# Scores of two differential-attention layers: stacked fp32r passes in place of row-tiled f32 pairs

## The chip, the cores and the metric

The kernel runs on one core of a Trainium2 chip, as one program of five instruction streams: TensorE (matmuls), VectorE, ScalarE, GpSimd and SyncE (here only a DMA queue). The metric is the device time of one execution in microseconds, lower is better.

## What is computed

A decoder of five layers on 512 tokens of width 1024. The first layer mixes a sparse and a dense attention. The other four have a mixer each (differential, stick-breaking, sliding window, differential) and a gated feed-forward network with a short convolution. The change touches the two differential mixers alone:

```
def diff_attention(h, w_qkv, lam, subln, rel_bias, lambda_init):
    qkv = h @ w_qkv                                  # q, k: 8 heads x 2 parts x 64; v: 8 heads x 128
    ...
    s = einsum('bqhjd,bkhjd->bhjqk', qb, k).astype(float32) * scale + bias
    s = where(dist >= 0, s, NEG)
    p = softmax(s, axis=-1)
    a = p[:, :, 0] - lam_full * p[:, :, 1]
    return einsum('bhqk,bkhe->bqhe', a.astype(v.dtype), v)
...
o = rmsnorm(o, subln) * (1.0 - lambda_init)
```

All is float32.

## The kernel before, in words

**Large matmuls.** Weights arrive in pieces of 128x2048 (1 MB) by DMA into raw. ScalarE copies a piece to whi in fp32r (split_hi, line 1270), which rounds it; GpSimd computes the rest, wlo = raw - whi, in four operations of 128x512 (line 1219). The activations lie likewise as xh and xl. Each product is three fp32r matmuls (three_passes, line 481): high by high, high by low, low by high. Three slots hold pieces.

**A diff mixer** (mix_diff, one function on each engine) has 12 pieces: q and k of one tile together, and after every second tile one of v. A tile is one head: its two parts j = 0, 1 lie in partitions 0 to 63 and 64 to 127 of qt (queries) and kt (keys), both [128, 512]. There are 8 tiles, t = 0 to 7. A projection half is a unit; VectorE takes unit after unit from PSUM into qt, kt or v (take_qk_v, lines 2135 and 2141), times the norm factor r.

**TensorE's order** is written by hand. The projections and the first part of the output projection are cut into quanta (about three matmuls of 512 columns), and work.fill(n) puts n of them between the attention's steps. STARTS gives for each tile the quantum at which its scores begin. A tile's turn on TensorE is: scores (score_pair for i = 0 to 3, with 128, 256, 384 and 512 keys, each a plain f32 matmul for each part, whose operands fill 64 rows and can run side by side, line 978; two quanta after each i), pv of the tile before (line 1022), six quanta, the sum of squares of the tile before (line 1028), more quanta, then the transposes of this tile's weights (turn, line 983), two quanta, next tile.

**The loop through the other engines**, in the order of each queue. VectorE: eight reductions of scores plus bias (line 2176), a unit, the output of the tile before out of PSUM (od, line 2187), its low part ol (line 2191), reciprocals, four scalings of e1 (line 2201), a unit, four combining passes over e (line 2206), ov from the sum of squares (line 2213), od times the norm (line 2216), a unit, next tile. ScalarE: the copy aT of the transposed weights (line 1541), oh (line 1545), eight exps (line 1526), the bias load of a later tile (a DMA, line 1513), the square (line 1557), Ln and Exp for the norm (lines 1562 and 1564), and between them, where HI_AT says, split_hi of coming pieces. Odd and even tiles differ in which unit is the last one that VectorE takes before the next scores: that of k of the next tile after an odd t, one of v after an even t (k is then taken ahead of the combining passes), and in where the splits lie.

Of the kernel before, what the change touches and what calls it, by code (L numbers as in the profile page):

```python
# [14 lines left out]
P = 128  # L15
# [131 lines left out]
def some_after(table, unit, first=0):  # L147
# [18 lines left out]

STARTS = {"diff": (24, 47, 70, 92, 115, 139, 163, 184), "stick": (24, 46, 68, 91, 115, 139, 163, 181),
          "window": (30, 44, 60, 68, 76, 84, 92, 100)}
# [12 lines left out]
def plan_stages():  # L181
# [12 lines left out]
    def mix(mixer):  # L194
        n = len(PIECES_OF[mixer])
        t = {"piece": n, "pu_ready": 2 * n, "pu_taken": 2 * n, "su_ready": 8 * TILES, "su_taken": 8 * TILES,
             "r_turned": 1, "rtok_ready": 1, "pv_done": TILES, "oh_ready": TILES, "ol_ready": TILES}
        heads = TILES if mixer == "diff" else 2 * TILES
        t.update({"turned": heads, "at_ready": heads})
        if mixer == "diff":  # L200
            t.update(exped=64, rl_ready=8, c1_ready=8, e1_scaled=32, normed=32, o_taken=8, osq_ready=8, osum_done=8,
                     ov_ready=8, oln_ready=8, ors_ready=8, on_ready=8)
# [90 lines left out]
class Memory:  # L293
# [3 lines left out]
    def __init__(self, nc, ctx):  # L297
# [118 lines left out]

        self.e = [[self.at(f"e{i}{j}", [P, PACKED], o + 49152 + 10240 * i + 5120 * j) for j in range(2)]
                  for i in range(2)]
        self.aT = [self.at(f"aT{i}", [P, PACKED], o + 69632 + 5120 * i) for i in range(2)]
        self.toep = [self.at(f"toep{i}", [P, 2, S], o + 79872 + 4096 * i) for i in range(2)]  # L420
# [64 lines left out]
def tensor_program(pe, m, st, plan):  # L485
# [482 lines left out]
    def score_pair(b, t, i, qs, ks, lo, n):  # L968


        for j in range(2):
# [3 lines left out]
            else:  # L975
# [28 lines left out]
    def mix_diff(b, nb, ob):  # L1004
# [24 lines left out]
        for t in range(TILES):  # L1029
            work.fill_to(starts[t])  # L1030
            pe.wait_ge(m["pu_taken"], b.at("pu_taken", K_UNIT[t] + 1))
            for i in range(TT):
                score_pair(b, t, i, m.qt[t % 2], m.kt[t % 2], 0, CAUSAL_W[i])
# [152 lines left out]
def pool_program(pool, m, st, n_pieces):  # L1186
# [11 lines left out]
    def norm_queries(k, half):  # L1198


        x = (rearranged(m.q_b, "p h t c -> p (h t) c"), rearranged(m.q_a, "p t f (h c) -> p (t f h) c", c=A_DIM))[k]
        part = x[:, 16 * half:16 * half + 16]
        pool.wait_ge(m["q_rotated"], k + 1)
        pool.tensor_tensor(part, part, m.q_norm[:, k, 16 * half:16 * half + 16].unsqueeze(2).broadcast_to(
            [P, 16, part.shape[2]]), ALU.mult).then_inc(m["q_normed"], 1)
    between = {st["heads"].at("piece", 1): [(0, 0)], st["heads"].at("piece", 2): [(0, 1)],
               b.at("piece", 0): [(1, 0), (1, 1)]}
    for p in range(1, n_pieces):
# [53 lines left out]
def scalar_program(act, m, d, st, plan, n_pieces, out):  # L1262
# [257 lines left out]
    def tile_exps(b, t, i, e, widths, offs):  # L1520


        for j in range(2):
# [3 lines left out]
                           accum_out=m.lsum[:, t % 2, j, i:i + 1]).then_inc(m["exped"], 1)  # L1527

    def mix_diff(b, layer):
        scale = 1.0 - lambda_init(layer)  # L1530
        act.wait_ge(m["bias_stored"], 32)
        load_bias(0)
        load_bias(1)
        split_hi(b, 2)
        for t in range(TILES + 2):
            hi_at(b, "diff", t, 0)
            if 1 <= t < TILES + 1:
                act.wait_ge(m["turned"], b.at("turned", t))
# [13 lines left out]
            if 1 <= t < TILES + 1:  # L1552
# [180 lines left out]
def vector_program(dve, m, st, plan):  # L1733
# [409 lines left out]

    def take_qk_v(b, unit, factor):


        g, n = divmod(unit, 6)
        if unit >= TILES * 3:
            return
        if n == 4 and g == 0:  # L2150
            take_rtok(b)
        if n >= 4:
            take_v(b, unit, m.v[g % 2], n - 4)
        elif n % 2 == 0:
            take_feature(b, unit, m.qt[n // 2], factor)
        else:
            take_feature(b, unit, m.kt[n // 2], 1.0)

    def mix_diff(b, layer):
# [3 lines left out]
        def block(t, j, i):  # L2163
            return m.e[t % 2][j][:, BLOCK_OFF[i]:BLOCK_OFF[i] + CAUSAL_W[i]]
        take_qk_v(b, 0, -0.125)
        take_qk_v(b, 1, -0.125)
        for t in range(TILES + 2):
            if t < TILES:
# [10 lines left out]
                if t == TILES - 1:  # L2179
                    take_qk_v(b, 3 * t + 1, -0.125)  # L2180
                take_qk_v(b, 3 * t + 2, -0.125)
            if 1 <= t < TILES + 1:
# [10 lines left out]
            if t < TILES:  # L2193
# [9 lines left out]
                take_qk_v(b, 3 * t + 3, -0.125)  # L2203
                for i in range(TT):
# [13 lines left out]
            if t < TILES - 2:  # L2218
                take_qk_v(b, 3 * t + 4, -0.125)

# [449 lines left out]
```

## Time and profile before

| | us |
|---|---|
| three timed runs | 2693.04, 2695.01, 2697.74 (median 2695.01) |
| span of the profiled execution | 2693.6 |
| TensorE busy | 2653.5 (99%) |
| VectorE, ScalarE, GpSimd busy | 1460.7, 1122.8, 1167.0 |

No time of the profiled execution outside its span is given; the span lies within the timed runs. Matmuls are pipelined, so a row's duration holds some latency: what one costs is the distance between starts. The diff layers' scores lie at 376 to 551 us and at 2100 to 2275 us; the two stretches are alike.

### The profile page before, as it was taken

The page shows a single profiled execution, that of the slowest core. Times are in us where ns is not written, and L with a number is a line of the kernel's source. Part 1 is how long each engine was busy: PE and PEld are TensorE (multiplying, and loading weights), DVE is VectorE, ACT ScalarE, POOL GpSimd, SP SyncE. Part 2 cuts the span into 40 slices and gives each one's busy share as a digit, 9 for nine tenths or more (in the row PEclk, how much of TensorE's full clock was granted, in tenths as well). Part 3 has the DMA queues.
Part 4 walks back from the last instruction along what each step waited for, and adds up shares of the span by engine and source line. Part 5 has one row for each costly group of instructions (what it writes and reads, how often), then busy time and mean ns, then how long its engine had stood idle before and what let it go on. Part 6 is the DMA issues. An engine that isn't in the chain of part 4 may idle for free.

```text
span 2693.6 us, 32187 instructions
## 1 busy us (share of the span) xinstructions
PE 2653.5 (99%) x12935; PEld 2126.5 (79%) x12935; DVE 1460.7 (54%) x2615; ACT 1122.8 (42%) x1521; POOL 1167.0 (43%) x880
## 2 busy tenths in 40 slices
PE   8999999999999999999999999999999999999998
PEld 7787677778888877778888876888888777888887
DVE  5888556657554145657554145575522565575522
ACT  4544544444333236653333236443333344443332
POOL 3454443335445532335445541354455332454453
PEclk9999999999999999999999999999999999999999
DMA  4224032222223221112223331222233222222232
GB/s 164 79 94 172 1 133 86 70 73 96 106 96 110 104 88 63 63 65 98 104 94 110 109 110 48 79 94 98 106 109 110 94 87 71 94 94 94 94 122 81
DMA packets 46597, 253.44 MB, mean 94 GB/s; under 512 B 4528, under 2 KB 11200, under 8 KB 18928
## 3 DMA queue, kind: packets, MB, share of 16 engines
q1 hardware_dynamic: 35376, 231.92, 24.3%
q10 hardware_dynamic: 11072, 19.47, 2.2%
q8 instruction: 102, 1.67, 0.2%
q14 instruction: 47, 0.39, 0.0%
HBM read 249.21 MB, written 10.55 MB: 96 GB/s over the span
## 4 chain that ended last, share of the span: by engine, by line
PE 92%; DVE 4%; ACT 2%; POOL 1%; issue 1%; DMA 0%; SPq 0%; DVEq 0%; ACTq 0%
PE ring L481 79%; PE ring L978 3%; PE turn L983 2%; PE turn L481 1%; PE out L1022 1%; POOL wlo L1219 1%; PE ring L776 1%; PE ring L645 1%; PE out L792 1%; DVE sp L2238 1%; PE out L1028 0%; DVE e L2206 0%; PE out L1110 0%; ACT whi L1270 0%; DVE z L2241 0%
## 5 line engine op out<-in xcount | busy, mean ns | idle before, releaser
L1219 POOL TENSOR_TENSOR wlo<-raw,whi 128x512 fp32r<-128x512 f32 x840 | 1121.8, 1367 | 1456.9 <-ACT whi L1270 1456.8
L481 PE MATMUL ring<-xh,whi 128*128 128x512 f32 x1888 | 753.4, 399 | 9.3 <-DVE xl L1753 8.4
L481 PE MATMUL ring<-xh,wlo 128*128 128x512 f32 x1888 | 736.6, 390 | 0.0
L481 PE MATMUL ring<-xl,whi 128*128 128x512 f32 x1888 | 736.5, 390 | 0.0
L1270 ACT ACTIVATE whi<-raw 128x2048 fp32r<-128x2048 f32 x215 | 411.3, 1914 | 437.1 <-DMA raw<-in_pieces 421.8
L481 PEld LDWEIGHTS ring<-xh,whi 128*128 128x128 f32 x1888 | 354.9, 188 | 114.9 <-issue 41.1
L481 PEld LDWEIGHTS ring<-xh,wlo 128*128 128x128 f32 x1888 | 354.9, 188 | 75.3
L481 PEld LDWEIGHTS ring<-xl,whi 128*128 128x128 f32 x1888 | 355.2, 188 | 72.3 <-issue 3.4
L2391 DVE SCALAR_TENSOR_TENSOR taps<-u,conv,taps 128x511 f32<-128x511 f32 (+1 forms) x344 | 295.7, 905 | 17.3 <-ACT taps L1695 14.8
L2405 DVE TENSOR_TENSOR u<-ring,r 128x512 f32<-128x512 f32 x168 | 114.4, 687 | 299.7 <-PE ring L481 299.7
L481 PE MATMUL ring<-hh,whi 128*128 128x512 f32 (+1 forms) x693 | 265.3, 383 | 0.0
L481 PE MATMUL ring<-hl,whi 128*128 128x512 f32 (+1 forms) x693 | 265.1, 383 | 0.0
L481 PE MATMUL ring<-hh,wlo 128*128 128x512 f32 (+1 forms) x693 | 265.1, 383 | 0.0
L1695 ACT ACTIVATE taps<-u,conv 128x512 f32<-128x512 f32 x172 | 137.9, 809 | 304.5 <-DVE u L2405 304.5
L2379 DVE TENSOR_TENSOR h<-ring,h 128x512 f32<-128x512 f32 x64 | 44.1, 689 | 317.8 <-PE ring L861 277.2
L481 PE MATMUL ring<-whi,xh 128*128 128x256 f32 (+1 forms) x576 | 180.9, 314 | 0.8 <-POOL wlo L1219 0.8
L481 PE MATMUL ring<-wlo,xh 128*128 128x256 f32 (+1 forms) x576 | 172.9, 300 | 0.0
L481 PE MATMUL ring<-whi,xl 128*128 128x256 f32 (+1 forms) x576 | 172.8, 300 | 0.0
L481 PEld LDWEIGHTS ring<-hh,wlo 128*128 128x128 f32 x693 | 130.2, 188 | 25.5
L481 PEld LDWEIGHTS ring<-hh,whi 128*128 128x128 f32 x693 | 130.2, 188 | 25.4
L481 PEld LDWEIGHTS ring<-hl,whi 128*128 128x128 f32 x693 | 130.2, 188 | 25.4
L1698 ACT ACTIVATE taps<-taps 128x512 f32<-128x512 f32 x88 | 55.7, 633 | 172.3 <-DVE taps L2391 172.3
(304 smaller groups left out, 3423.0 us busy)
## 6 DMA issues: line engine op xcount, KB each, us to landing
raw<-in_pieces SPq DMA_DIRECT2D x215, 1024.0 KB, 4.8
toep<-diag_store ACTq DMA_DIRECT2D x16, 512.0 KB, 3.6
diag_store<-diag_row ACTq DMA_DIRECT2D x1, 5120.0 KB, 25.6
band_store<-band_row ACTq DMA_DIRECT2D x1, 3072.0 KB, 33.1
h<-in_x SPq DMA_DIRECT2D x4, 512.0 KB, 6.3
wbias<-band_store ACTq DMA_DIRECT2D x4, 512.0 KB, 7.2
raw<-in_pieces SPq DMA_DIRECT2D x4, 256.0 KB, 6.4
result<-h SPq DMA_DIRECT2D x2, 512.0 KB, 3.0
```

Of the source, the lines that this page charges most:

```text
L481: ins = pe.matmul(out, stationary, moving, start=first and n == 0, stop=last and n == 2)
L645: ins = pe.matmul(out, x[:, tok], weights[slot][:, w], start=begins, stop=ends)
L776: pe.matmul(bank(("score", p, j, i))[:, 0:n], q[:, i * P:(i + 1) * P], k[:, 0:n], start=True, stop=True).then_inc(m["unit_ready"], 1)
L978: pe.matmul(m.ring[2 + j][:, 0:n], qs[part, i * P:(i + 1) * P], ks[part, lo:lo + n], start=True, stop=True).then_inc(m["su_ready"], 1)
L983: ins = pe.transpose(m.turn[:, to:to + P], src[:, at:at + P], m.ident[:])
L1219: ins = pool.tensor_tensor(m.wlo[slot][:, part], m.raw[slot][:, part], m.whi[slot][:, part].bitcast(F32), ALU.subtract)
L1270: act.activation(m.whi[p % SLOTS][:], m.raw[p % SLOTS][:], ACT.Copy).then_inc(m["hi_done"], 1)
L1695: act.activation(taps[g][:], m.u[g][:], ACT.Identity, scale=cols[:, 4 * g + 2:4 * g + 3], bias=cols[:, 4 * g + 3:4 * g + 4]).then_inc(m["t ...
L1698: act.activation(taps[0][0:rows, :], taps[0][0:rows, :], ACT.Silu).then_inc(m["silu"], 1)
L2379: dve.tensor_tensor(m.h[:, k, :], ring(b, k)[:], m.h[:, k, :], ALU.add).then_inc(m["unit_taken"], 1)
L2391: dve.scalar_tensor_tensor(y[:, shift:S], m.u[g][:, 0:S - shift], cols[:, tap:tap + 1], y[:, shift:S], ALU.mult, ALU.add).then_inc(m[signa ...
L2405: dve.tensor_tensor(m.u[g][:], ring(b, 2 * t + g)[:], m.r[:], ALU.mult).then_inc(m["unit_taken"], 1)
```

## The change

Every query and key tile gets a high part (fp32r) and a low part (the rest). In the new q2[:, j, 0] both partition halves hold the high part of q of head part j, in q2[:, j, 1] both hold its low part. k2[j] holds the high part of k in the half of its own j and the low part in the other half. One matmul over all 128 rows of q2[:, j, 0] with k2[j] thus gives high by high plus high by low, one of q2[:, j, 1] low by high plus low by low. Four fp32r matmuls of full height replace two f32 matmuls of half height.

To prepare them: ScalarE copies the high parts (queries_high, keys_high, two operations each); GpSimd subtracts for the queries (queries_low, two operations, the second after the first); VectorE subtracts for the keys straight into the other half (keys_low, two operations); two DMAs of 256 KB from ScalarE's queue copy the query parts to the other partition half (double_queries). TensorE waits for both DMAs and for keys_low before a tile's scores. To make room, aT and the second e buffer are single now. STARTS of the diff mixers is later. In the diff, queries_low runs on GpSimd, after the low half of piece 1, 3, 5, 6, 8, 9, 11 and 12 for the tiles in turn; double_queries and the first mix_diff are ScalarE's, keys_low and the second mix_diff VectorE's.

```
-STARTS = {"diff": (24, 47, 70, 92, 115, 139, 163, 184), ...
+STARTS = {"diff": (30, 50, 72, 95, 119, 141, 166, 185), ...
...
+            out, keys = m.ring[2 + j][:, 0:n], m.k2[j][:, lo:lo + n]
+            pe.matmul(out, m.q2[:, j, 0, i * P:(i + 1) * P], keys, start=True, stop=False)
+            pe.matmul(out, m.q2[:, j, 1, i * P:(i + 1) * P], keys, start=False, stop=True).then_inc(m["su_ready"], 1)
...
-            pe.wait_ge(m["pu_taken"], b.at("pu_taken", K_UNIT[t] + 1))
+            pe.wait_ge(m["q_doubled"], b.at("q_doubled", 32 * t + 32))
+            pe.wait_ge(m["k_low"], b.at("k_low", 2 * t + 2))
...
+    def queries_low(b, t):
+        pool.wait_ge(m["q_high"], b.at("q_high", 2 * t + 2))
+        for j in range(2):
+            half = slice(64 * j, 64 * j + 64)
+            if j:
+                pool.wait_ge(m["q_low"], b.at("q_low", 2 * t + 1))
+            pool.tensor_tensor(m.q2[half, j, 1, :], m.qt[t % 2][half, :], m.q2[half, j, 0, :].bitcast(F32),
+                               ALU.subtract).then_inc(m["q_low"], 1)
...
+    def double_queries(b, t):
+        act.wait_ge(m["q_low"], b.at("q_low", 2 * t + 2))
+        for j in range(2):
+            half, other = slice(64 * j, 64 * j + 64), slice(64 - 64 * j, 128 - 64 * j)
+            act.dma_start(m.q2[other, j, :, :].bitcast(F32),
+                          m.q2[half, j, :, :].bitcast(F32)).then_inc(m["q_doubled"], 16)
...
+    def keys_low(b, t):
+        dve.wait_ge(m["k_high"], b.at("k_high", 2 * t + 2))
+        for j in range(2):
+            half, other = slice(64 * j, 64 * j + 64), slice(64 - 64 * j, 128 - 64 * j)
+            dve.tensor_tensor(m.k2[j][other, :], m.kt[t % 2][half, :], m.k2[j][half, :].bitcast(F32),
+                              ALU.subtract).then_inc(m["k_low"], 1)
...
     def mix_diff(b, layer):
+        queries_high(b, 0)
+        keys_high(b, 0)
         split_hi(b, 2)
+        double_queries(b, 0)
...
             hi_at(b, "diff", t, 2)
+            if t + 1 < TILES:
+                queries_high(b, t + 1)
...
+            if t + 1 < TILES:
+                keys_high(b, t + 1)
+                double_queries(b, t + 1)
...
     def mix_diff(b, layer):
             if t < TILES - 2:
-                take_qk_v(b, 3 * t + 4, -0.125)
+                take_qk_v(b, 3 * t + 4, -0.125, True)
+            if t + 1 < TILES:
+                keys_low(b, t + 1)
```

ScalarE in step 3 of the first diff layer, before, from the square of tile 2 to the next tile's first copies:

```order
L1557 ACTIVATE sq_73<-od2_197 128x512 [waits osum_done,o_taken]
L1270 ACTIVATE whi0_55<-raw0_52 128x2048 [waits raw0]
L1562 ACTIVATE ov0_193<-ov0_193 128x512 [waits ov_ready]
L1564 ACTIVATE ov0_193<-ov0_193 128x512 [waits oln_ready]
L1541 ACTIVATE aT1_190<-turn 128x1280 [waits pv_done,turned]
L1545 ACTIVATE oh_177<-od2_197 128x512 [waits on_ready]
```

The same place after:

```order
L1620 ACTIVATE sq_73<-od2_198 128x512 [waits osum_done,o_taken]
L1308 ACTIVATE whi0_55<-raw0_52 128x2048 [waits raw0]
L1572 ACTIVATE q2_189<-qt0_179 64x512 [waits pu_taken]
L1572 ACTIVATE q2_189<-qt0_179 64x512
L1627 ACTIVATE ov0_194<-ov0_194 128x512 [waits ov_ready]
L1629 ACTIVATE ov0_194<-ov0_194 128x512 [waits oln_ready]
L1579 ACTIVATE k20_190<-kt0_181 64x512 [waits pu_taken]
L1579 ACTIVATE k21_191<-kt0_181 64x512
L1586 DMA q2_189<-q2_189 64x1024 [waits q_low]
L1586 DMA q2_189<-q2_189 64x1024
L1604 ACTIVATE aT<-turn 128x1280 [waits pv_done,turned]
```

The query copies stand ahead of Ln and Exp, the key copies and both DMAs behind them and ahead of the next tile's aT.

GpSimd after, from the queries of tile 3 to the piece behind those of tile 4 (before, the L1252 rows alone stood there, as L1219):

```order
L1233 TENSOR_TENSOR q2_189<-qt1_180,q2_189 64x512 [waits q_high,lo_done]
L1233 TENSOR_TENSOR q2_189<-qt1_180,q2_189 64x512 [waits q_low]
L1252 TENSOR_TENSOR wlo2_60<-raw2_54,whi2_57 128x512 [waits hi_done,q_low]
L1252 TENSOR_TENSOR wlo2_60<-raw2_54,whi2_57 128x512 x3
L1252 TENSOR_TENSOR wlo0_58<-raw0_52,whi0_55 128x512 [waits hi_done]
L1252 TENSOR_TENSOR wlo0_58<-raw0_52,whi0_55 128x512 x3
L1233 TENSOR_TENSOR q2_189<-qt0_179,q2_189 64x512 [waits q_high,lo_done]
L1233 TENSOR_TENSOR q2_189<-qt0_179,q2_189 64x512 [waits q_low]
L1252 TENSOR_TENSOR wlo1_59<-raw1_53,whi1_56 128x512 [waits hi_done,q_low]
```

The queries of tile 4 stand behind the low half of piece 8 and ahead of that of piece 9.

## Rows read from the trace of the kernel before

**Rows 1.** The page: busy time by engine, and the chain by engine.

```profile
PE 2653.5 (99%) x12935; PEld 2126.5 (79%) x12935; DVE 1460.7 (54%) x2615; ACT 1122.8 (42%) x1521; POOL 1167.0 (43%) x880
...
PE 92%; DVE 4%; ACT 2%; POOL 1%; issue 1%; DMA 0%; SPq 0%; DVEq 0%; ACTq 0%
```

**Rows 2.** Timeline of TensorE (start, us, engine, line, operation): first pair; 256 columns.

```profile
376.11 0.39 PE L481 MATMUL turn<-xh,wlo 128*128 128x512 f32 x1
376.43 0.49 PE L978 MATMUL ring<-kt,qt 64*128 64x128 f32 x4
...
377.18 0.39 PE L481 MATMUL turn<-xl,whi 128*128 128x512 f32 x1
377.41 0.40 PE L481 MATMUL turn<-xh,wlo 128*128 128x512 f32 x1
...
394.93 0.28 PE L481 MATMUL ring<-whi,xl 128*128 128x256 f32 x1
395.05 0.28 PE L481 MATMUL ring<-whi,xh 128*128 128x256 f32 x1
```

**Rows 3.** Timeline of TensorE: the widest pair of tile 0.

```profile
382.74 0.40 PE L481 MATMUL turn<-xh,wlo 128*128 128x512 f32 x1
383.07 1.13 PE L978 MATMUL ring<-kt,qt 64*128 64x512 f32 x4
...
384.46 0.39 PE L481 MATMUL turn<-xl,whi 128*128 128x512 f32 x1
```

**Rows 4.** Timeline of TensorE: score starts of tiles 3, 4, 5, 7, a pv.

```profile
445.93 0.49 PE L978 MATMUL ring<-kt,qt 64*128 64x128 f32 x4
...
455.88 2.39 PE L1022 MATMUL out<-aT,v 128*128 128x512 f32 x8 [0.51 <-DVE v L2135]
...
471.06 0.49 PE L978 MATMUL ring<-kt,qt 64*128 64x128 f32 x4 [0.52 <-DVE kt L2141]
...
495.80 0.49 PE L978 MATMUL ring<-kt,qt 64*128 64x128 f32 x4
...
543.89 0.49 PE L978 MATMUL ring<-kt,qt 64*128 64x128 f32 x4
```

**Rows 5.** Timelines of VectorE, ScalarE and GpSimd, step 3.

```profile
461.80 5.88 DVE L2206 SCALAR_TENSOR_TENSOR e<-e,rl,e 128x128 f32<-128x128 f32 x4
...
469.65 0.75 DVE L2216 SCALAR_TENSOR_TENSOR od<-od,cols,ov 128x512 f32<-128x512 f32 x1 [1.37 <-ACT ov L1564]
470.32 0.69 DVE L2141 SCALAR_TENSOR_TENSOR kt<-ring,r 128x512 f32<-128x512 f32 x1
...
468.31 0.64 ACT L1562 ACTIVATE ov<-ov 128x512 f32<-128x512 f32 x1 [6.84 <-DVE ov L2213]
...
461.55 5.57 POOL L1219 TENSOR_TENSOR wlo<-raw,whi 128x512 fp32r<-128x512 f32 x4 [9.45 <-ACT whi L1270]
```

**Rows 6.** Timeline of VectorE, end of step 4.

```profile
489.90 1.93 DVE L2206 SCALAR_TENSOR_TENSOR e<-e,rl,e 128x128 f32<-128x128 f32 x4
...
493.80 0.75 DVE L2216 SCALAR_TENSOR_TENSOR od<-od,cols,ov 128x512 f32<-128x512 f32 x1 [1.36 <-ACT ov L1564]
494.47 0.68 DVE L2135 TENSOR_TENSOR v<-ring,rtok 128x512 f32<-128x512 f32 x1
```

**Rows 7.** DMA issues: size of one in KB, median us to landing.

```profile
toep<-diag_store ACTq DMA_DIRECT2D x16, 512.0 KB, 3.6
...
result<-h ACTq DMA_DIRECT2D x1, 256.0 KB, 3.4
...
diag_row<-diag ACTq DMA_DIRECT2D x1, 40.0 KB, 1.7
```

**Rows 8.** Timeline of TensorE: its first matmuls.

```profile
8.45 0.77 PE L481 MATMUL ring<-xh,whi 128*128 128x512 f32 x1 [8.45 <-DVE xl L1753]
9.01 0.63 PE L481 MATMUL ring<-xl,whi 128*128 128x512 f32 x1
9.44 0.63 PE L481 MATMUL ring<-xh,wlo 128*128 128x512 f32 x1
```

More of the change, by code:

```diff
@@ L165 @@
 SUMS_AHEAD = 2
-STARTS = {"diff": (24, 47, 70, 92, 115, 139, 163, 184), "stick": (24, 46, 68, 91, 115, 139, 163, 181),
+STARTS = {"diff": (30, 50, 72, 95, 119, 141, 166, 185), "stick": (24, 46, 68, 91, 115, 139, 163, 181),
           "window": (30, 44, 60, 68, 76, 84, 92, 100)}
@@ L200, in mix @@
         if mixer == "diff":
+            t.update(q_high=16, q_low=16, k_high=16, k_low=16, q_doubled=8 * 32)
             t.update(exped=64, rl_ready=8, c1_ready=8, e1_scaled=32, normed=32, o_taken=8, osq_ready=8, osum_done=8,
@@ L415, in __init__ @@
         self.v = [self.at(f"v{i}", [P, TT, 256], o + 40960 + 4096 * i) for i in range(2)]
[L417 to L419 removed]
+        e_1 = self.at("e1", [P, PACKED], o + 59392)
+        self.e = [[self.at(f"e{i}0", [P, PACKED], o + 49152 + 5120 * i), e_1] for i in range(2)]
+        self.aT = self.at("aT", [P, PACKED], o + 64512)
+        self.q2 = self.at("q2", [P, 2, 2, S], o + 69632, F32R)
+        self.k2 = [self.at(f"k2{j}", [P, S], o + 14336 + 16384 * j, F32R) for j in range(2)]
         self.toep = [self.at(f"toep{i}", [P, 2, S], o + 79872 + 4096 * i) for i in range(2)]
@@ L1205, in norm_queries @@
             [P, 16, part.shape[2]]), ALU.mult).then_inc(m["q_normed"], 1)
+    def queries_low(b, t):
[6 more added lines that the diff above has]
+                               ALU.subtract).then_inc(m["q_low"], 1)
+    queries = {}
+    for l in range(N_LAYERS):
+        mb, at = st[f"mix{l}"], {"diff": (1, 3, 5, 6, 8, 9, 11, 12)}.get(MIXER[l], ())
+        queries.update({mb.at("piece", j): (mb, t) for t, j in enumerate(at)})
     between = {st["heads"].at("piece", 1): [(0, 0)], st["heads"].at("piece", 2): [(0, 1)],
@@ L1223, in pool_program @@
             norm_queries(k, half)
+        if p in queries:
+            mb, t = queries[p]
+            pool.wait_ge(m["lo_done"], p - sum(v < p for v in by_vector))
+            queries_low(mb, t)
+            pool.wait_ge(m["q_low"], mb.at("q_low", 2 * t + 2))
 def sync_program(sp, m, d, ends, finish):
@@ L1527, in tile_exps, with queries_high, keys_high @@
                            accum_out=m.lsum[:, t % 2, j, i:i + 1]).then_inc(m["exped"], 1)
+    def queries_high(b, t):
+        act.wait_ge(m["pu_taken"], b.at("pu_taken", K_UNIT[t]))
+        for j in range(2):
+            half = slice(64 * j, 64 * j + 64)
+            act.activation(m.q2[half, j, 0, :], m.qt[t % 2][half, :], ACT.Copy).then_inc(m["q_high"], 1)
+    def keys_high(b, t):
+        act.wait_ge(m["pu_taken"], b.at("pu_taken", K_UNIT[t] + 1))
+        for j in range(2):
+            half = slice(64 * j, 64 * j + 64)
+            act.activation(m.k2[j][half, :], m.kt[t % 2][half, :], ACT.Copy).then_inc(m["k_high"], 1)
+    def double_queries(b, t):
+        act.wait_ge(m["q_low"], b.at("q_low", 2 * t + 2))
+        for j in range(2):
+            half, other = slice(64 * j, 64 * j + 64), slice(64 - 64 * j, 128 - 64 * j)
+            act.dma_start(m.q2[other, j, :, :].bitcast(F32),
+                          m.q2[half, j, :, :].bitcast(F32)).then_inc(m["q_doubled"], 16)
     def mix_diff(b, layer):
@@ L2142, in take_feature, with take_qk_v @@
                                  ALU.mult).then_inc(m["pu_taken"], 1)
-    def take_qk_v(b, unit, factor):
+    def keys_low(b, t):
+        dve.wait_ge(m["k_high"], b.at("k_high", 2 * t + 2))
+        for j in range(2):
+            half, other = slice(64 * j, 64 * j + 64), slice(64 - 64 * j, 128 - 64 * j)
+            dve.tensor_tensor(m.k2[j][other, :], m.kt[t % 2][half, :], m.k2[j][half, :].bitcast(F32),
+                              ALU.subtract).then_inc(m["k_low"], 1)
+    def take_qk_v(b, unit, factor, stacked=False):
         g, n = divmod(unit, 6)
@@ L2154, in take_qk_v @@
         elif n % 2 == 0:
+            if stacked and g >= 1:
+                dve.wait_ge(m["q_low"], b.at("q_low", 4 * g + n - 2))
             take_feature(b, unit, m.qt[n // 2], factor)
@@ L2164, in block @@
             return m.e[t % 2][j][:, BLOCK_OFF[i]:BLOCK_OFF[i] + CAUSAL_W[i]]
-        take_qk_v(b, 0, -0.125)
-        take_qk_v(b, 1, -0.125)
+        take_qk_v(b, 0, -0.125, True)
+        take_qk_v(b, 1, -0.125, True)
+        keys_low(b, 0)
         for t in range(TILES + 2):
```

22 lines of the change are left out of this document (14 added, 8 removed).

## The prediction, made before the changed kernel was run

> **What bounds the kernel now.** I read the page first. TensorE is busy 99% of the span and holds 92% of the chain that ended last, VectorE 54% and 4% [rows 1]. So a microsecond of TensorE work is worth a microsecond only where nothing else is nearly late. I therefore went to the timeline of one diff layer and looked at each score start. The eight tiles begin from 376.43 to 543.89, seven intervals of 23.92 us on average [rows 2, 4]. At two of them TensorE has no more than a breath to spare: tile 4 begins at 471.06 after 0.52 us of idling for VectorE's kt [rows 4], whose write began at 470.32 [rows 5]; for tile 5 the last VectorE work of the step begins at 494.47 and lasts 0.68, and the scores begin at 495.80 [rows 4, 6]. The reader is to see two chains of equal length side by side: TensorE's own work, and the loop scores, exps, scaling, norm of the head before, next projection taken, scores. The change shortens the first and lengthens the second.
>
> **TensorE's part (removed and added).** The last fp32r matmul before the first pair starts at 376.11, the second one after it at 377.18. Two fp32r matmuls of 512 columns take 2 x 0.23 (377.18 to 377.41), so the 128-column pair occupies 1.07 - 0.46 = 0.61 us [rows 2]. The 512-column pair: 384.46 - 382.74 - 0.46 = 1.26 [rows 3]. The steps between are even, so 256 and 384 columns lie at 0.83 and 1.04: 3.74 us a tile. The new pairs are four fp32r matmuls over all rows. At 512 columns one costs 0.23, at 256 columns 0.12 [rows 2, 3], so at 384 it is 0.175. No fp32r matmul of 128 columns is in the trace: between half of 0.12 and the 0.21 of a plain f32 stream (each 128 columns more add 0.21 to a pair); I take 0.12, the nearest row, because a weight load goes with each. A tile: 4 x (0.12 + 0.12 + 0.175 + 0.23) = 2.58 us, a saving of 1.16 (0.8 to 1.4). For 16 tiles that is 18.6 us, if TensorE alone set the time.
>
> The TensorEngine Tiling page of the Trainium skill (section Theoretical Speedup) gives row tiling up to 2x for a contraction of 64 or less, and so speaks against this change. By that rule alone, with equal work per column, giving up the halves would cost about 1.7 us a tile, some 27 us in all. The rows decide otherwise: a plain f32 pair streams at 0.21 per 128 columns, and so do four fp32r matmuls (0.23 at 512 columns is one quarter of 0.92).
>
> **The loop (added waits).** I replay a step from its score start S. Shift first: the shorter scores bring all that hangs on them 1.1 us forward.
>
> Odd step, 3 to 4 (S = 445.93). Before: GpSimd computes the low half of piece 8 from 461.55 for 5.57 us, and VectorE's four passes over e, started at 461.80, last 5.88 us [rows 5]; the same four take 1.93 at 489.90 where GpSimd is idle [rows 6]. ov follows them at once (467.6), od starts at 469.65, kt at 470.32 [rows 5]. After: all this 1.1 earlier, so ov at S + 20.6. The low half of the queries (two GpSimd operations of 1.4, 5.57 / 4 each [rows 5]) is queued behind piece 8, S + 20.0 to 22.8, and od, with two operands in SBUF, stands in it: 0.3 more. kt is taken by S + 24.0. Now the new work in series. ScalarE's keys_high is two copies; one of 128x512 there is 0.64 [rows 5], 0.1 of which the next one covers, so 1.1: S + 25.2. Then two branches: VectorE's keys_low, two operations at 0.67 (469.65 to 470.32 [rows 5]), ends at 26.5; and the query DMAs, which stand behind keys_high in ScalarE's queue, are issued at 25.2 and must land.
>
> The DMA's price has no row of its kind. A 256 KB store from this queue lands in 3.4 us, a 512 KB load in 3.6, a 40 KB store in 1.7 [rows 7]. I take 2.8 for two of 256 KB between the memories of one core, and 1.7 to 3.6 for the range. The DMA: Bandwidth & Descriptors page of the Trainium skill (section Anatomy of one DMA) gives about 2.0 us fixed and 436 GB/s; an estimate from it for 512 KB is 3.2 us, which would add 0.4 to each step.
> So S to S is 28.0 in odd steps. TensorE itself is ready far earlier: 25.13 - 0.5 (its wait) - 0.5 (a wait for v, at 455.88) [rows 4] - 1.16, plus one quantum (24 in place of 23, 0.7) = 23.7. It would idle some 4.3 us.
>
> Even step, 4 to 5 (S = 471.06). GpSimd is busy early here, and the queries' low half follows to S + 19.1, over the start of the four passes; that eats the shift, and I leave them ending where they do now, with ov at S + 20.7 (489.90 + 1.93), od at 22.7 (493.80), v at 23.4 (494.47) [rows 6]. ScalarE does keys_high under od and v, to S + 23.9. keys_low ends at 24.1 + 1.2 = 25.3; the DMAs land at 23.9 + 2.8 = 26.7. S to S is 26.7 for steps 2, 4 and 6.
>
> Step 0 has no earlier head to normalise. What rules it is the queue of GpSimd (queries' low half to about S + 19.1), then the DMA: 21.9. Sum of the seven: 21.9 + 3 x 28.0 + 3 x 26.7 = 186.0 against 167.5 now [rows 2, 4]: 18.5 more.
>
> **Ahead of and behind the seven.** The first start moves from quantum 24 to 30 (4.2 us at 0.69), that is 376.43 to 380.6. ScalarE's queue gets queries_high and keys_high (until about 377.5, as q and k of tile 0 are taken only when r is ready, just ahead of 376.43) in front of the 1.9 us split of piece 2, and the first DMAs behind that, so they leave at 379.4 and land at 382.2: 5.8 late. Behind the last start one quantum less and 1.16 of scores: 1.9 less. The moves of STARTS change no amount of work.
>
> **At nothing:** the single aT (its copy waits for the pv of the tile before, done long ahead of the turn), the single e1 (VectorE and ScalarE go over it in order), the wait of a q take for q_low (two tiles old). GpSimd's queries wait for q_high with pieces queued behind them, and TensorE waits for those pieces: q_high is given before the piece ahead of it is finished in odd and even steps, so nothing is held; if ScalarE gave it late, each microsecond would go to the next piece.
>
> **Sum.** Per layer 18.5 + 5.8 - 1.9 = 22.4, two diff layers 44.8. The profiled execution's span is 2693.6 and the timed runs 2693.0 to 2697.7 (median 2695.0), so nothing visible lies between the two: 2693.6 + 44.8 = 2738.4, I say 2739.
> From below: DMA 1.7, keys_low then the last (odd 26.5, even 25.3), step 0 at 21.0, first DMAs 4.7 late: 8.6 + 4.7 - 1.9 = 11.7 a layer, 2717. From above: DMA 3.6 on each of eight starts, 2 x 8 x 0.8 = 13 more: 2751.
>
> **Rivals.**
> - Chain hidden (faster). The DMA and both low halves finish under TensorE's work; the 18.6 us come out whole and, with STARTS later, no start waits: 2693.6 - 18.6 = 2675. For it: ScalarE idles 6.84 us before ov's Ln [rows 5], so queries_high is free. Against it: the rest of the loop is full now, TensorE already waited 0.52 at tile 4. It decides only if the loop from S to k_low and q_doubled is under 23 us; with the rows above it is 25.3 at the least.
> - Clock falls (slower still). After 8.45 us without TensorE work at the kernel's start, fp32r matmuls began 0.43 us apart (9.01, 9.44), where 0.23 is usual [rows 8]: half the clock for about 11 of them, 2.2 us lost. If each of the 14 stalls of 3 to 4 us did this: 31 us on top, 2770. The Trainium skill's page TensorE: Matmul & The Clock Gate (section Why this matters for your kernels) warns of idle gaps between bursts of matmuls in the same sense. No gap of 3 to 4 us inside the diff layers of before shows either outcome.
> - Wash. If GpSimd's part falls out of VectorE's way and the DMA lands in under 2 us while the first start costs nothing, a layer loses about as much as it saves: 2693.6 +/- 5. It needs both new chains to be 2 us shorter than their rows.
> - The change doesn't do what it says: if four stacked matmuls streamed like plain f32, a tile would cost 4 x (0.21 + 0.43 + 0.64 + 0.85) = 8.5 us on TensorE, 4.8 more, 76 us: 2770 or above. The kernel's fp32r projections show 0.23 at 512 columns, so I give it 1 in 50.
>
> **Chances.** Loop sets the time, 2717 to 2751: 0.64. With falls of the clock, 2751 to 2775: 0.15. Not what it says: 0.02. Wash: 0.07. Hidden, faster: 0.12. The likeliest gives 2739. The range 2705 to 2768 holds the first and most of the second. A difference under 0.2% (5.4 us) can't be told from none here: faster 0.13, same 0.06, slower 0.81.
>
> **What would show it.** Each tile's first score matmul after an idle of 3 to 5 us, released by the DMA of q2 or VectorE's k2 (if by the projection's kt: no); S to S near 28 and 27; the four new matmuls of the widest pair at 0.23 each; GpSimd's two operations right behind a piece; and the clock in the stalls. I am wrong if TensorE's idle time in the diff layers stays near today's few microseconds a layer, or if the step shortens to 22 or 23.

## Result: slower than forecast

| | us |
|---|---|
| before, timed beside the changed kernel, median | 2695.36 |
| after, four runs | 2780.78 to 2786.95, median 2782.72 |
| ratio | 1.0328, 95% interval 1.0316 to 1.034 |
| forecast | 2739, range 2705 to 2768 |

The direction was right, the size was not: the change costs 87 us where 44 were forecast, and the time lies beyond the range. The profiled execution spans 2782.7 us, 89.1 more than before's.

The page of after, its first busy line, the chain by engine and the new DMA's line (size of one, median us to landing); before's are in [rows 1]:

```profile
PE 2675.7 (96%) x12935; PEld 2178.5 (78%) x12935; DVE 1499.6 (54%) x2647; ACT 1163.1 (42%) x1585; POOL 1211.5 (44%) x912
...
PE 84%; DVE 7%; ACT 3%; POOL 2%; DMA 2%; issue 1%; ACTq 0%; SPq 0%; DVEq 0%
...
q<-q ACTq DMA_DIRECT2D x32, 256.0 KB, 3.5
```

TensorE issues as many matmuls as before (12935; the trace may miss a few) but is busy 22.2 us longer, and idle (span less busy) 107.0 us where it was 40.1. Two losses, then: 66.9 us of idling, and matmuls that take longer although the new ones are cheaper.

Waits of TensorE in after, by what ended them (us in total, times, longest):

```profile
PE ring L997 <- DMA q<-q: 49.6, 14, 5.1
PE ring L488 <- DVE kt L2209: 9.7, 4, 2.8
...
PE turn L1002 <- DVE e L2285: 6.2, 4, 2.5
PE ring L488 <- DVE v L2203: 3.6, 4, 1.6
```

The first line is the new DMA, at 14 of 16 score starts. The second is a wait that before did not have: a projection waits for the PSUM bank because VectorE takes kt late (in before kt held up score starts alone, 0.52 at tile 4, [rows 4]). The third is new too: transposes wait for the combining passes over e, the longest of layer one 2.48 at 578.56, in step 6.

Timeline of TensorE, after: the eight score starts of the first diff layer (start, us of one, line; in brackets the idling ahead and what ended it), to be set beside [rows 2, 4]:

```profile
383.21 0.33 PE L997 MATMUL ring<-k,q 128*128 128x128 f32 x1 [3.57 <-DMA q<-q]
...
409.24 0.47 PE L997 MATMUL ring<-k,q 128*128 128x128 f32 x1 [4.52 <-DMA q<-q]
...
440.98 0.48 PE L997 MATMUL ring<-k,q 128*128 128x128 f32 x1 [5.15 <-DMA q<-q]
...
470.71 0.33 PE L997 MATMUL ring<-k,q 128*128 128x128 f32 x1
470.88 0.28 PE L998 MATMUL ring<-k,q 128*128 128x128 f32 x1
470.99 0.27 PE L997 MATMUL ring<-k,q 128*128 128x128 f32 x1
...
499.06 0.47 PE L997 MATMUL ring<-k,q 128*128 128x128 f32 x1 [4.39 <-DMA q<-q]
499.33 0.41 PE L998 MATMUL ring<-k,q 128*128 128x128 f32 x1
499.54 0.41 PE L997 MATMUL ring<-k,q 128*128 128x128 f32 x1
...
528.38 0.33 PE L997 MATMUL ring<-k,q 128*128 128x128 f32 x1 [0.97 <-DMA q<-q]
...
556.79 0.33 PE L997 MATMUL ring<-k,q 128*128 128x128 f32 x1 [3.70 <-DMA q<-q]
...
585.53 0.35 PE L997 MATMUL ring<-k,q 128*128 128x128 f32 x1 [2.38 <-DMA q<-q]
```

The seven intervals are 26.03, 31.74, 29.73, 28.35, 29.32, 28.41 and 28.74, sum 202.3 (before 167.5). Behind the stall of 4.39 us the same matmul takes 0.41 and they lie 0.21 apart, where at tile 3, with no stall, they take 0.27 and lie 0.11 apart.

Busy time in stretches, after, one for each interval (bounds; length, then busy time of TensorE, its weight loads, VectorE, ScalarE and GpSimd; granted clock, DMA share, GB/s). Below them, before's stretch for step 3:

```profile
383.00:409.20 26.20, 20.65 (x138) 18.94 (x138) 15.51 (x32) 12.05 (x23) 11.01 (x8) 0.92 0.38 121
409.20:441.00 31.80, 25.06 (x103) 19.60 (x103) 15.19 (x34) 12.78 (x26) 12.90 (x10) 0.88 0.21 67
441.00:470.70 29.70, 26.94 (x150) 23.84 (x150) 18.77 (x35) 13.16 (x26) 8.30 (x7) 0.86 0.23 71
470.70:499.00 28.30, 23.68 (x112) 18.66 (x111) 17.22 (x35) 13.97 (x28) 13.24 (x10) 0.96 0.34 112
499.00:528.40 29.40, 26.26 (x142) 22.97 (x142) 18.81 (x35) 13.21 (x26) 8.39 (x7) 0.86 0.24 72
528.40:556.80 28.40, 24.42 (x121) 19.52 (x121) 17.21 (x35) 13.93 (x28) 13.14 (x10) 1.00 0.34 112
556.80:585.50 28.70, 23.86 (x120) 19.85 (x120) 18.13 (x34) 13.17 (x26) 8.36 (x7) 0.88 0.18 55
```

```profile
445.90:471.00 25.10, 24.12 (x118) 17.43 (x117) 16.18 (x35) 12.43 (x25) 10.59 (x8) 1.00 0.29 97
```

The clock was at 1.00 in all seven of before. Now it falls from 2.4 to 1.2 GHz in six of seven. Length times the missing share, summed over the seven, is 18.8 us of clock. That is more than TensorE lost, because the clock can fall while TensorE still idles, which costs nothing. Step 3's 0.96 is such a case; its last stretch, with the stall, and the first of step 4:

```profile
494.60:499.00 4.40, 0.06 (x1) 0.00 (x0) 1.56 (x3) 3.12 (x4) 0.00 (x0) 0.77 0.47 119
499.00:502.00 3.00, 2.94 (x9) 2.56 (x10) 0.59 (x4) 0.88 (x4) 0.00 (x0) 0.50 0.00 0
```

### The profile page after: what moved, and what is told of

Its sections match the earlier page's. It is cut to its first block, busy times and chain, and to the rows that moved or that the text cites. A ratio compares the mean times of both kernels' runs of the same rounds, so it can differ in the third digit from the quotient of the medians.

```text
span 2782.7 us, 32393 instructions
## 1 busy us (share of the span) xinstructions
PE 2675.7 (96%) x12935; PEld 2178.5 (78%) x12935; DVE 1499.6 (54%) x2647; ACT 1163.1 (42%) x1585; POOL 1211.5 (44%) x912
## 3 DMA queue, kind: packets, MB, share of 16 engines
q1 hardware_dynamic: 35376, 231.92, 23.6%
## 4 chain that ended last, share of the span: by engine, by line
PE 84%; DVE 7%; ACT 3%; POOL 2%; DMA 2%; issue 1%; ACTq 0%; SPq 0%; DVEq 0%
PE ring L488 72%; POOL wlo L1252 2%; DMA q<-q 2%; PE turn L1002 2%; PE ring L985 2%; DVE e L2280 1%; PE out L1041 1%; DVE e L2285 1%; PE ring L652 1%; PE ring L997 1%; PE ring L783 1%; PE ring L998 1%; ACT whi L1308 1%; PE out L799 1%; PE turn L488 1%
## 5 line engine op out<-in xcount | busy, mean ns | idle before, releaser
L1252 POOL TENSOR_TENSOR wlo<-raw,whi 128x512 fp32r<-128x512 f32 x840 | 1121.3, 1366 | 1470.4 <-ACT whi L1308 1470.4
L2472 DVE SCALAR_TENSOR_TENSOR taps<-u,conv,taps 128x511 f32<-128x511 f32 (+1 forms) x344 | 297.0, 909 | 16.3 <-ACT taps L1763 13.3
L488 PEld LDWEIGHTS ring<-whi,xh 128*128 128x128 f32 x576 | 115.6, 201 | 25.0 <-DVE kt L2209 10.5
```

The source lines that it names most:

```text
L488: ins = pe.matmul(out, stationary, moving, start=first and n == 0, stop=last and n == 2)
L1252: ins = pool.tensor_tensor(m.wlo[slot][:, part], m.raw[slot][:, part], m.whi[slot][:, part].bitcast(F32), ALU.subtract)
L2472: dve.scalar_tensor_tensor(y[:, shift:S], m.u[g][:, 0:S - shift], cols[:, tap:tap + 1], y[:, shift:S], ALU.mult, ALU.add).then_inc(m[signa ...
```

## Where the steps went

**Odd step 3** (start 470.71). Timelines of VectorE, ScalarE and GpSimd, after:

```profile
483.46 1.28 DVE L2280 TENSOR_SCALAR e<-e,c 128x128 f32<-128x128 f32 x4
...
485.25 5.88 DVE L2285 SCALAR_TENSOR_TENSOR e<-e,rl,e 128x128 f32<-128x128 f32 x4
...
494.11 0.68 DVE L2209 SCALAR_TENSOR_TENSOR kt<-ring,r 128x512 f32<-128x512 f32 x1
496.14 1.40 DVE L2217 TENSOR_TENSOR k<-kt,k 64x512 fp32r<-64x512 f32 x2 [1.35 <-ACT k L1579]
...
494.82 0.63 ACT L1579 ACTIVATE k<-kt 64x512 fp32r<-64x512 f32 x1 [1.77 <-DVE kt L2209]
494.83 1.13 ACTq L1586 DMA_DIRECT2D q<-q  x2
...
490.66 2.98 POOL L1233 TENSOR_TENSOR q<-qt,q 64x512 fp32r<-64x512 f32 x2
```

kt is taken at 494.79, the low keys end at 497.54, the two DMAs are issued from 494.83 and the last lands at the score start, 499.06: 4.2 us after the first issue. The DMA is last by 1.5 us.

**Even step 2** (start 440.98). Timelines of GpSimd, VectorE and TensorE, after:

```profile
453.94 5.47 POOL L1252 TENSOR_TENSOR wlo<-raw,whi 128x512 fp32r<-128x512 f32 x4 [17.34 <-ACT whi L1308]
459.49 2.61 POOL L1233 TENSOR_TENSOR q<-qt,q 64x512 fp32r<-64x512 f32 x2
...
456.99 5.39 DVE L2280 TENSOR_SCALAR e<-e,c 128x128 f32<-128x128 f32 x4
462.30 0.68 DVE L2209 SCALAR_TENSOR_TENSOR kt<-ring,r 128x512 f32<-128x512 f32 x1
...
463.04 0.58 PE L488 MATMUL ring<-whi,xh 128*128 128x256 f32 x1 [2.76 <-DVE kt L2209]
463.41 0.41 PE L488 MATMUL ring<-wlo,xh 128*128 128x256 f32 x1
```

GpSimd's low queries sit directly behind the low half of a piece. VectorE's scaling of e1, which takes 1.28 where GpSimd is idle (483.46, above), lasts 5.39 us and ends at 462.38, just behind GpSimd's last operation (462.10). Part of that is old: in before's step 2, under the piece alone, it took 3.30. Timelines of VectorE, before, then run 6 below, in which GpSimd has no low queries:

```profile
437.53 3.30 DVE L2201 TENSOR_SCALAR e<-e,c 128x128 f32<-128x128 f32 x4
...
455.37 3.30 DVE L2283 TENSOR_SCALAR e<-e,c 128x128 f32<-128x128 f32 x4
```

The low queries add 2.1. So kt comes late, and TensorE waits 2.76 in the middle of a step, which lowers its clock too (0.41 for 256 columns, 0.28 in [rows 2]). At the end of the step, 470.71, it waits for nothing: the length of this step is TensorE's own busy time and the stall (26.94 + 2.76), and the busy time holds slow matmuls (clock 0.86 over 29.7 us, at most 4.2 lost). The SBUF — State Buffer page of the Trainium skill (section SBUF: two separate sides) says that an operation of VectorE of certain kinds and one of GpSimd exclude each other for the whole instruction on a shared pair of ports; the 5.39 beside 1.28 agrees with that.

**Steps 0 and 1.** Timelines of GpSimd and ScalarE's queue, after: step 0, then step 1.

```profile
401.68 3.29 POOL L1233 TENSOR_TENSOR q<-qt,q 64x512 fp32r<-64x512 f32 x2
...
405.00 1.12 ACTq L1586 DMA_DIRECT2D q<-q  x2
406.16 1.91 ACT L1308 ACTIVATE whi<-raw 128x2048 fp32r<-128x2048 f32 x1 [7.74 <-issue]
...
433.62 2.98 POOL L1233 TENSOR_TENSOR q<-qt,q 64x512 fp32r<-64x512 f32 x2
...
436.62 1.12 ACTq L1586 DMA_DIRECT2D q<-q  x2
```

In both, the low queries are the last to be ready (404.97, 436.60). The pieces ahead of them began 12.8 and 18.3 after the score starts; in before, the pieces of these steps began 11.9 and 15.6 after them. The DMAs leave at once, and the scores start 4.2 and 4.4 us later. ScalarE stands in that wait as well: the row with 7.74 is a split that was queued behind it.

## The experiments

Theories before the first run. LOOP: the preparation lies in series with a loop that was full already, and the stacked matmuls are cheap. CLOCK: what exceeds the forecast is the clock behind the new stalls. Rival to both: the stacked matmuls themselves cost time. The first four runs set these apart, the next four try cures, the last three price the parts.

**1. The stacked matmuls alone.** VectorE writes q and k in fp32r, and nothing prepares or waits.

```
-            out, keys = m.ring[2 + j][:, 0:n], m.k2[j][:, lo:lo + n]
-            pe.matmul(out, m.q2[:, j, 0, i * P:(i + 1) * P], keys, start=True, stop=False)
-            pe.matmul(out, m.q2[:, j, 1, i * P:(i + 1) * P], keys, start=False, stop=True)...
+            out, keys, query = m.ring[2 + j][:, 0:n], m.kf[t % 2][:, lo:lo + n], m.qf[t % 2][:, i * P:(i + 1) * P]
+            pe.matmul(out, query, keys, start=True, stop=False)
+            pe.matmul(out, query, keys, start=False, stop=True)...
```

> The changed kernel with the four stacked fp32r matmuls, the new STARTS and the single buffers, but without any preparation: VectorE writes q and k straight in fp32r, both matmuls of a pair read the same full-height operands, no high and low parts, no DMAs, no new waits. Left out: the splitting, so the scores are twice a sum over both head parts. Theory LOOP (the matmuls are cheaper, the preparation is what costs): 2693.6 - 18.6 = 2675 to 2680, TensorE idle in the diff layers no more than before, clock 0.997. Rival MATMULS (the stacked matmuls or the later starts are themselves slower than the row-tiled pairs, 128 columns above all): 2700 or more.

Measured: 2684.19, ratio 0.9961 (0.9947 to 0.9975) to a before of 2695.42. TensorE is busy 14.6 us less than before, but idles 6.4 more, where no more idling was expected. The rival falls: with the later STARTS and the single buffers, the matmuls are a gain, of 11 us where 15 to 20 were expected.

**2. The preparation alone.** All of after, with the old row-tiled f32 scores.

```
-                stacked_pair(b, t, i, 0, CAUSAL_W[i])
+                score_pair(b, t, i, m.qt[t % 2], m.kt[t % 2], 0, CAUSAL_W[i])
```

> The changed kernel with all its preparation and waits, but the scores as before: row-tiled plain f32 pairs on qt and kt. Theory LOOP: the preparation alone carries the loss; the pairs are about 1.1 us a tile longer and lie in the loop, so 2783 + 16 = 2795 to 2805, idle before the scores as in the changed kernel (3 to 5 us at most tiles), clock near 0.98. Rival MATMULS: the loss goes with the stacked matmuls, so 2700 to 2740.

Measured: 2805.06, ratio 1.0411 (1.0396 to 1.0427). The preparation costs 110 us, and the cheaper matmuls give back 22 of it. That is more than the 11 us of run 1; the loop runs through the score matmuls, which may be why, but this was not tested.

**3. No DMA.** ScalarE and GpSimd write all 128 partitions, and TensorE waits for GpSimd's q_low in place of the DMAs. The exchange between the partition halves is left out.

```
-            act.activation(m.q2[half, j, 0, :], m.qt[t % 2][half, :], ACT.Copy)...
+            act.activation(m.q2[:, j, 0, :], m.qt[t % 2][:], ACT.Copy)...
-                double_queries(b, t + 1)
```

> The changed kernel without the DMAs that copy the query parts to the other partition half: ScalarE and GpSimd write all 128 partitions with the same number of instructions of the same length, and TensorE waits for GpSimd's q_low. Left out: the exchange between the halves, so the other half holds the wrong head part. Theory LOOP: keys_low is the last release. By my replay odd steps fall from 28.4 to 26.9 and even ones by 1.5 or more, the idle before scores shrinks from 4 to 5 us to under 3 us, and with shorter idling the clock falls less often: 2783 - 14 x 1.5 = 2762 if the clock falls stay, 2725 to 2740 if most of them go. Rival (another wait is as late as the DMA): under 8 us of gain, 2775 or more.

Measured: 2743.18, ratio 1.0184 (1.0169 to 1.0199): 40 less than after. The clock rose from 0.981 to 0.988. The waits for kt stayed (9.8 us). The DMA is the largest single part, and still 48 us are left. ScalarE's wait for the low queries goes with the DMAs, so the 40 hold that too.

**4. Filler.** After with idle matmuls (12, 14, 16, 0, 14, 0, 12 and 8 of 512 columns for the eight tiles) in front of the wait.

```
+                for _ in range(FILLER[t]):
+                    pe.matmul(m.ring[2][:], m.xh[:, 0, 0:P], m.xh[:, 0, :], start=True, stop=True)
             pe.wait_ge(m["q_doubled"], b.at("q_doubled", 32 * t + 32))
```

> The changed kernel with idle matmuls added on TensorE in front of the wait for the queries: 12, 14, 16, 0, 14, 0, 12 and 8 fp32r matmuls of 128x512 into a free PSUM bank before tiles 0 to 7 (76 a layer, 17.5 us a layer at 0.23 each), whose result is overwritten. More work, nothing else changed. Theory CLOCK (of the 87 us about 39 are matmuls that ran at half clock after each stall): the fillers lie in time that was idle, the clock returns to 0.997 and the time falls to 2740 to 2750. Rival (the clock costs little, the loop alone sets the time): no gain, 2780 to 2790, or slower by what the fillers overrun.

Measured: 2766.04, ratio 1.0266 (1.0251 to 1.0282), clock 0.994. With 35 us more to do on TensorE the kernel is 17 us faster, so the clock is a true part of the loss. The waits for the DMA fall from 49.6 to 19.7. It did not reach the 2740 to 2750 expected: the intervals sum to 193.4, still 7 above the forecast's 186.0. Steps 2 and 4 fell from 29.7 and 29.3 to 27.3 and 27.2 although the waits for kt stayed (9.7); step 3 stayed at 28.3.

**5. The DMAs earlier in ScalarE's order**: ahead of the key copies in odd steps, ahead of Ln in even ones.

```
                 queries_high(b, t + 1)
+                if t % 2 == 0:
+                    double_queries(b, t + 1)
...
+                if t % 2:
+                    double_queries(b, t + 1)
                 keys_high(b, t + 1)
-                double_queries(b, t + 1)
```

> The changed kernel with one thing reordered on ScalarE: the query DMAs stand ahead of keys_high after odd tiles and ahead of the norm's Ln after even ones, so that they leave as soon as GpSimd's q_low is there (about 1.2 us earlier after odd, 4 us after even tiles). Theory LOOP (DMA issue and landing are the last release at most tiles, keys_low is 1.1 us behind it): about 1.1 us less at tiles 1, 2, 4, 5, 6, 7, nothing at tile 3, which doesn't wait for the DMA: 6.8 a layer, 2783 - 14 = 2769, or 2760 if some falls of the clock go with it. Rival (the DMA isn't the last release by more than a hair): 2778 to 2785.

Measured: 2775.05, ratio 1.0289 (1.0273 to 1.0304): 8 less than after, between what was expected (2769 or less) and the rival (2778 or more). Odd steps 3 and 5 fell to 27.1 and 27.3, even steps 2 and 4 stayed at 29.8 and 29.3, and step 6 fell to 27.9. So in steps 2 and 4 the order of the DMA decides nothing; in odd ones it frees 1.2 us, because they can't leave ahead of the low queries (ready at 493.6 in after's step 3), and in after they left at 494.83 already, together with the first key copy.

**6. The low queries on VectorE**, behind its combining passes.

```
+                if t + 1 < TILES:
+                    queries_low(b, t + 1)
```

> The changed kernel with the queries' low half on VectorE (two operations of 0.69 behind the combining passes) and not on GpSimd. Theory LOCK (after even tiles, GpSimd's two query operations right behind a piece keep VectorE's scaling of e1 at 5.4 us in place of 3.3, so kt is taken late and TensorE waits for its bank, 9.7 us in all): the scaling is back at 3.3 us and the bank waits fall under 3 us in all. The 1.4 us on VectorE lie in the loop, so the time changes little: 2783 +/- 8. Rival (the late kt comes from the half clock ahead of it): scaling and bank waits stay as they are.

Measured: 2782.56, ratio 1.0317 (1.0302 to 1.0333): no difference. The scaling of e1 in step 2 is back at 3.30 and the waits for kt went (9.7 to 1.2 us), as expected, so the late kt comes from GpSimd's low queries and not from the slow clock ahead of it. But the waits for the DMA rose from 49.6 to 62.2: step 0 fell to 23.6, while steps 3 and 5 grew from 28.4 to 31.0 and 32.4.

**7. Cures together**: 5, 6, the split of piece 2 ahead of the first query copies, and less filler (8, 8, 8, 4, 8, 4, 8, 4).

> All that helped in one correct kernel: DMAs early, the queries' low half on VectorE, the split of piece 2 ahead of tile 0's copies as before the change, and filler matmuls (8, 8, 8, 4, 8, 4, 8, 4) that keep the clock. If the terms add: 2783 - 14 (DMA) - 21 (clock) - 4 (first start) = 2744. If it were under 2695 the loop would not be the bound; the loop theory says it stays above 2730, since keys_high, keys_low and the low queries are still in series with a loop that was full.

Measured: 2762.31, ratio 1.0242 (1.0225 to 1.026). The gains do not add up: 2744 was expected. It is the best form that does all of the new computation, and 66 us above before.

**8. No DMA, low queries on VectorE** (3 and 6).

> No DMAs (as in the kernel without them: ScalarE and VectorE write all 128 partitions, so the halves aren't exchanged, which is left out) and the queries' low half on VectorE. What is left of the preparation is five vector and scalar operations pairs in the loop. From the 2743 of the kernel without DMAs: after even tiles 0.7 less, after odd ones up to 1.0 more, and the bank waits (9.8 us) gone: 2735 to 2745. If GpSimd's lock cost more than the replay says: under 2730.

Measured: 2764.45, ratio 1.025 (1.0235 to 1.0265): 21 slower than run 3, where it was to be no slower. Timeline of VectorE, the low queries in a step where GpSimd works and in one where it is idle:

```profile
429.25 3.46 DVE L2209 TENSOR_TENSOR q<-qt,q 128x512 fp32r<-128x512 f32 x2
...
461.03 1.28 DVE L2209 TENSOR_TENSOR q<-qt,q 128x512 fp32r<-128x512 f32 x2
```

On VectorE they are part of the loop, and slow where GpSimd works. In step 0 of layer one they take 3.42 and v is taken behind them; TensorE waits 3.57 for it, and the step lasts 27.7 where it lasted 23.2 in run 3. Step 1 grew from 26.1 to 29.4.

**9 to 11. The price of each part**, from run 3 (2743.18), where no DMA stands in front.

Run 9 drops VectorE's low keys (the first lines taken out below), run 10 GpSimd's low queries (the second), run 11 both.

```
-            if t + 1 < TILES:
-                keys_low(b, t + 1)
...
-            queries_low(mb, t)
```

> Asks what VectorE's two operations of keys_low cost, beside the kernel without DMAs (2743.2). Left out: keys_low; ScalarE's two key copies write all 128 partitions instead and TensorE waits for them. Theory (every operation between the loop's last projection and the scores is paid in full, because the loop was already as long as TensorE's work): two operations of 0.67 in each of 14 steps and two first tiles, 16 x 1.3 = 21 less, 2722, and a little more if stalls no longer let the clock fall. Rival (GpSimd's queries set the start, keys_low lies beside them): within 5 of 2743.

> Asks what GpSimd's two operations of queries_low cost, beside the same kernel without DMAs (2743.2). Left out: queries_low; the second matmul reads the high queries again. Theory: in even steps it holds VectorE's scaling of e1 (5.39 where it was 3.3) and so the take of the next keys, in step 0 it is the last thing the scores wait for; 2 to 2.8 us in four of seven steps and 0.3 in the other three: 20 to 24 less, 2719 to 2723. Rival (it only fills time in which VectorE would wait anyway, since nothing was won by moving it to VectorE): within 5 of 2743.

> Both of the above left out: of all the preparation only ScalarE's four copies of 64 or 128 rows a tile are left, and the single buffers. Theory (costs in series add up): 2743 - 21 - 22 = 2700, at most 16 above the kernel that has the stacked matmuls alone (2684), as two copies a tile, 1.1 us, stay in the loop. Rival (single aT and e1 buffers or the copies of the queries cost by themselves): above 2710, and then TensorE's waits name aT or e.

Measured: run 9 2714.54, ratio 1.0069 (1.0054 to 1.0084), 29 less than run 3. Run 10 2725.08, ratio 1.0108 (1.0093 to 1.0123), 18 less. Run 11 2694.56, ratio 1.0 (0.999 to 1.0009), 49 less. The two parts add up (47 and 49), so both rivals that put a part under other work fall. The low keys cost more than their 21 us of run time; the clock of run 9 is 0.995 beside 0.988 in run 3, and TensorE is busy 18.1 us less with the same matmuls (2643.5, 2661.6). Waits of TensorE for kt and at the scores ("issue": no releaser that the trace shows), run 9, then run 10:

```profile
PE ring L488 <- DVE kt L2207: 9.8, 4, 2.8
...
PE ring L997 <- issue: 6.2, 6, 1.4
```

```profile
PE ring L997 <- issue: 23.4, 14, 2.6
...
PE ring L488 <- DVE kt L2202: 1.2, 2, 0.6
```

With the low queries on GpSimd (after and runs 2 to 5 and 9) the waits for kt are 9.7 to 10.6 us, without them there (runs 6 to 8, 10 and 11) 1.2: that ties the wait to them. Without the low keys it is the wait at the scores that shrinks (18.5 in run 3 to 6.2). Page of run 11:

```profile
PE 2639.0 (98%) x12935; PEld 2146.8 (80%) x12935; DVE 1465.3 (54%) x2615; ACT 1155.2 (43%) x1585; POOL 1169.6 (43%) x880
```

The same matmuls of the same shapes kept TensorE busy 2639.0 here and 2675.7 in after: 36.7 us more busy time for the same work. The clock is the difference that the traces show (0.998 and 0.981).

The ladder from before, from the medians:

| step | us |
|---|---|
| stacked matmuls, new STARTS, single buffers (run 1) | -11.2 |
| ScalarE's copies (run 11 less run 1) | +10.4 |
| low keys and low queries (run 3 less run 11) | +48.6 |
| the DMAs, with ScalarE's wait ahead of them (after less run 3) | +39.5 |
| sum | +87.3 |

The last two contain the falls of the clock that come with them. What part is clock depends on the loop around it: in run 4, 17 us of the 87 came back with the clock kept up.

## Why the prediction was right and wrong

The 89.1 us between the spans are: first starts 6.8 and 6.6 later (376.43 to 383.21 in layer one), intervals 34.9 and 36.7 longer, tails behind the last start 2.1 longer each. The forecast had 11.6, 37.0 and -3.8. Its error of 44.3 is 1.8, 34.5 and 8.0.

- **TensorE's part: right.** Matmuls of 128 columns lie 0.11 apart, tile 3's four of 512 columns 0.23 (476.60, 476.83). Alone they gave 14.6 us of busy time, 11 of time; 18.6 was the sum. The 27 us that the prediction worked out from row tiling did not show; its 1.7 a tile can't be followed from the rows.
- **That the loop sets the time and TensorE waits: right.** 4.39 us of idling at tile 4 where some 4.3 was forecast. Over the whole kernel the forecast implied 44.8 + 18.6 = 63.4 us of idling more; it was 66.9. That this is so near is partly luck: the 66.9 hold 9.7 of waits for kt in mid-step, which the forecast did not have, and the starts of tile 3 did not wait at all.
- **What TensorE does after it has waited: this step failed.** The forecast took every matmul at full clock and put the fall of the clock aside as a rival of 0.15, at 2.2 us a stall. Busy time was to fall by 18.6 and rose by 22.2: 40.8 off. By busy time and idling that is nearly the whole error; in time less of it counts, as some lies where TensorE would have waited anyway. Run 4 got back 17 in all, and 8.9 of the 16.3 by which layer one's intervals exceed the forecast; the rest is in the terms below, and how it divides is not shown. The rival had the mechanism and about the right price (31 us), though its 2770 was short as well. It should have been the likeliest case: the only long idle stretch in the trace, [rows 8], spoke for it, and nothing against it.
- **Even steps: the clock and a wrong place, 2.0 to 3.0 us short each** (29.73, 29.32, 28.74, forecast 26.7). With the clock kept up (run 4) steps 2 and 4 are 27.3 and 27.2, so most of what they lack is the clock. I put the low queries over the start of the combining passes. They lay over the scaling of e1 just ahead, which delays kt; I had followed only what comes behind the passes. Runs 6 and 10 show that wait tied to them; it is a stall of its own (2.76, 2.11) with slow matmuls behind it.
- **Odd steps 3 and 5: right sum (28.35, 28.41, forecast 28.0), two errors in it.** The DMAs left 1.1 earlier than I had them, as the issue did not stand behind the copies, and landed 4.2 after the first issue, not 2.8. Two of them one behind the other, each issued in about 0.56 (1.13 for both) and landing 3.5 after that, are what [rows 7] at 3.4 to 3.6 would have said. The value between the 1.7 of 40 KB and the 3.4 of 256 KB had no ground: the size was known, 256 KB. The 3.2 that the prediction works out for both from the Trainium skill was 1.0 short too; the section that it names is on DMAs that GpSimd issues, and these are ScalarE's. Two slips in the sums are small: the 0.3 for od is missing from the 24.0 (471.01 - 445.93 - 1.1), with it the odd step is 28.3; and in the case from below a DMA of 1.7 lands at 26.9 and 25.6, later than keys_low (26.5, 25.3), which puts the low end at 2721.
- **Step 1 counted as an odd step: 3.7 short** (31.74). Low queries at 27.4 after the start, not 22.8: the piece ahead of them began 2.7 later than in before. Why it did was not taken apart.
- **Step 0: 4.1 short** (26.03, forecast 21.9). Low queries at 21.8 rather than 19.1, the DMA 1.4 longer.
- **First start: 1.0 short.** DMAs left at 378.92 (forecast 379.4), landed at 383.21 (382.2).
- **Tail: 4.0 a layer short.** The last start follows a stall too (2.38 and 2.72), and slow matmuls follow it (clock 0.88 and 0.80 in the next 15 us); the rest was not taken apart.
- **Called nothing, and wasn't: ScalarE's wait for the low queries.** I named GpSimd's wait and who stands behind it, but not the one in double_queries, which held a split back in step 0.

The other rivals fell: the scores waited for the DMA at 14 of 16 starts, so the chain was not hidden, and the matmuls did what the change says.

## What to carry over

When a kernel's busiest engine is at 99%, a loop through the other engines may still be as long as its work; preparation put into that loop is paid for (here 47 us for the low parts), and cheaper matmuls then only make the wait longer. A stall that a change adds to TensorE has to be priced twice, as idling and as slow matmuls behind it. Moving an operation to another engine to clear a conflict helps only if its new place is not in the loop.

## What the runs showed of the hardware

- Stalls of like length did not act alike. Behind 4.39 us (499.06) the clock was at half, and behind 2.76 and 2.11 in mid-step (463.04, 521.07) too; behind 3.70 (556.79) the first matmuls still took 0.28, and the stretch fell to 0.88 later. After 0.97 (528.38) it stayed at 1.00. The TensorE: Matmul & The Clock Gate page of the Trainium skill (section Why this matters for your kernels) warns of idle gaps between bursts of matmuls; these rows agree with it, except that the fall did not always show in the first matmuls after the gap.
- Dummy matmuls in a wait can be worth their work: 35 us of them made the kernel 17 us faster (run 4).
- A DMA from ScalarE's queue is issued while the copy ahead of it in the same program still runs (494.83 beside a copy from 494.82), or before it starts: in step 4 both DMAs were issued from 524.17 on, the two copies ahead of them in the program ran from 524.70. Timeline of ScalarE and its queue, after:

```profile
524.17 1.12 ACTq L1586 DMA_DIRECT2D q<-q  x2
524.70 1.27 ACT L1579 ACTIVATE k<-kt 64x512 fp32r<-64x512 f32 x2
```

- VectorE's subtraction of two operands in SBUF takes 0.64 for 128x512 and 1.73 with GpSimd working (1.28 and 3.46 for two, run 8).
